# A causal depthwise convolution on TensorE: from four shifted copies of the input, five blocks in place of four

## The chip, the core and the metric

The kernel runs on one core of a Trainium2 chip. The metric is the device time of one execution in microseconds; before the change it was 1351.64 us (median of 3 runs, 1346.49 to 1356.22). Engines: TensorE (PE, with its weight loads as PEld) multiplies matrices from SBUF into PSUM, VectorE (DVE), ScalarE (ACT) and GpSimd (POOL) work element by element, SyncE (SP) only issues DMAs. ScalarE and GpSimd issue DMAs too; an issue stands in the engine's own order of instructions.

## The reference

One step of a two-layer decoder for 512 prompt tokens and 8 sample tokens, 1,024 channels. Layer 0 mixes by attention and pooling, layer 1 by a Conformer convolution; each has a mixture of 16 experts and a gated embedding behind it. The change is in the convolution of layer 1:

```
def conformer_conv(h, hist, w_in, w_dw, b_dw, ln_g, ln_b, w_out):
    a, g = jnp.split(h @ w_in, 2, axis=-1)
    u = a * jax.nn.sigmoid(g)
    up = jnp.concatenate([hist.astype(u.dtype), u], axis=1)
    y = lax.conv_general_dilated(up, w_dw[:, None, :].astype(up.dtype), window_strides=(1,), padding='VALID',
                                 dimension_numbers=('NWC', 'WIO', 'NWC'), feature_group_count=D_CONV) + b_dw
    y = jax.nn.silu(layernorm(y, ln_g, ln_b))
    return y @ w_out, up[:, -CONV_HIST:]
```

Each channel has its own filter of 31 taps over time. Everything is float32. The time also holds the other layer, the experts and the outputs, which the change leaves as they are.

## The kernel before

Channels lie on the 128 partitions, in 8 blocks (m = 0 to 7) of 128 channels; tokens lie along the free dimension: 512 of the prompt (`TP`) and 8 samples (`TS`).

**Input projection.** For each block, TensorE makes the gate and the value (`cg` and `ca`, L2065, two records for each float32 product), VectorE scales (L1941), ScalarE takes the sigmoid (L1309), and VectorE multiplies into `cu` (L1946 to L1953), which holds a block's 30 zeros of padding and 512 tokens. In between VectorE already runs 13 taps (`EARLY`) of the blocks that it convolves itself. ScalarE rounds the output weights in four halves (`output_high`, L1302), the last two behind the last sigmoid.

**Convolution.** Blocks 0 to 3 (`CONV_DVE` = 4) run on VectorE, 31 instructions over 512 tokens each (L1925, L1927). Blocks 4 to 7 run on TensorE in two steps. In the first (`quad_products`, L2597) 32 products, each of 32 partitions (32 channels) by 128 columns (these channels at 4 neighbouring taps), go into four PSUM banks, 8 groups of four taps one behind the other; four products run side by side in four groups of rows. Their weights are diagonal tables that GpSimd makes (L905). ScalarE copies the four banks to SBUF (L942). In the second (`fold_quads`, L2609) 16 products with pieces of the identity add the four taps, each moved by its own number of tokens; they have 128 rows and 32 columns of weights, four side by side in four groups of columns. ScalarE drains the result with the bias (L1320). TensorE runs the first step of the next block ahead of the fold of the block at hand.

**Behind it.** TensorE turns the last rows for two outputs (`crow`, `csrow`, L2020), VectorE adds the blocks, and the layer norm, the output projection and the experts of layer 1 follow. Meanwhile SyncE loads weights into a ring of six slots of 2 MB: as soon as the last `ca` is done, it issues the first two loads of the experts (L601).

**PSUM.** A list of jobs (`dense_plan`) gives the order of the fills. A job takes two banks, four jobs stand at once, and TensorE waits before a fill for the drain of the job four places ahead (`fill_wait`).

**Layer 0's routing.** TensorE turns the tokens into rows (`rows`), ScalarE scales and stores each of the five pieces to DRAM by a DMA of its own (L1140, L1143), and VectorE chooses the experts, for which TensorE forms ranks (`rank`, L2350) and a table.

Of the kernel before, what the change touches and what calls it, by code (L numbers as in the profile page):

```python
# [5 lines left out]
ALU = mybir.AluOpType  # L6
# [6 lines left out]
P = 128  # L13
D = 1024
# [31 lines left out]
CONV_DVE = 4  # L46
GATHERS = 3
MULT = 1.0 / D
# [51 lines left out]
def dense_plan():  # L100
# [6 lines left out]
    def moe(layer):  # L107
# [3 lines left out]
        order.extend(("rows", (layer, i), "act") for i in range(NRT))  # L111
        order.append(("rank", layer, "dve"))
# [50 lines left out]
def decoder_step(nc, a, out):  # L163

    with ExitStack() as ctx:
# [38 lines left out]
        wdw = sb("wdw", [P, KT, CW])  # L204
# [21 lines left out]
        fold = sb("fold", [P, 32])  # L226
        arena, arena_r = sb_parts("arena", [P, 16100])
# [139 lines left out]
        own_rows = ar(2, D)  # L367
        ch_rows = shaped(arena[0:120, ar.at:ar.at + 2 * D], (2, D))
        diags = [ar(4 * QUADS, 32) for _ in range(2)]
        csig = ar(2, T)  # L370
        c_row, cs_row = own_rows[0:CHIST, 0, :], own_rows[0:TS, 1, :]
        cprod = ar(TS * CW)
# [30 lines left out]
        s_hist, s_upz, s_cuz = sem("s_hist"), sem("s_upz"), sem("s_cuz")  # L403
# [32 lines left out]
        s_cin = sem("s_cin")  # L436
        s_csig, s_cu = sem("s_csig"), sem("s_cu")
        s_diag, s_dused = sem("s_diag"), sem("s_dused")
        s_acc, s_xc, s_lnx, s_silu = sem("s_acc"), sem("s_xc"), sem("s_lnx"), sem("s_silu")
        s_accsum = sem("s_accsum")  # L440
# [224 lines left out]
        def _(pool):  # L665
# [38 lines left out]
            for g in range(4):  # L704
                link(pool.affine_select(out=fold[:], in_=fold[:], compare_op=ALU.not_equal, fill=1.0, base=-32 * g,
                                        pattern=[[-1, 32]], channel_multiplier=1))
            link(pool.memset(one[:], 1.0))
# [84 lines left out]
            for layer in range(2):  # L792
# [96 lines left out]
                if layer == 0:  # L889
# [3 lines left out]
                    for g in range(2):  # L893
                        pool.dma_start(ch_rows[:, g, :], hs[g]).then_inc(s_cin, 16)
                    h_wait(pool, "ple0", KT - 1)
                    pool.memset(cu[:, :, 0:CPAD], 0.0).then_inc(s_cuz, 1)

                    def quad_weights(m):
# [1824 lines left out]
```

## Time and profile before

| | us |
|---|---|
| median of 3 runs (lowest, highest) | 1351.64 (1346.49, 1356.22) |
| the profiled execution | 1350.1 |
| its span from the first to the last instruction | 1348.4 |
| TensorE busy | 1267.9 (94%) |
| VectorE busy | 1012.1 (75%) |
| ScalarE busy | 714.2 (53%) |
| GpSimd busy | 249.2 (18%) |

The shares are means over stages with different limits; the convolution is a stretch of about 45 us at 810 to 854 us of the span. TensorE's products overlap in its pipeline, so a busy TensorE is not one at its peak. A product in float32 shows as two records. The mean granted clock of TensorE was 0.981 of its full speed.

### The profile page before, as it was taken

What the parts mean: (1) busy time and instruction counts of PE and PEld (TensorE: products, weight loads), DVE (VectorE), ACT (ScalarE), POOL (GpSimd) and SP (SyncE); (2) the same over time, 40 slices, a digit from 0 to 9 for tenths busy, and PEclk for the clock granted to TensorE, in tenths of its full rate; (3) what the DMA queues carried; (4) which work ended last, traced back from release to release, by engine and by line L of the source; (5) the groups of instructions that cost most, each with busy time, mean ns of one, the idle gap of its engine ahead of it and who ended that gap; (6) DMA issues with size and microseconds to landing.
All of it is one profiled execution on the core that took longest, in us unless ns stands there. A gap on an engine that the chain in (4) does not pass through costs nothing.

```text
span 1348.4 us, 16970 instructions
## 1 busy us (share of the span) xinstructions
PE 1267.9 (94%) x6599; PEld 1007.8 (75%) x6600; DVE 1012.1 (75%) x1025; ACT 714.2 (53%) x661; POOL 249.2 (18%) x259
## 2 busy tenths in 40 slices
PE   7999999979999999998999999997999999999897
PEld 5885455967788788776778884597778878887676
DVE  3698656367988888885746999845799888997664
ACT  4001564354688777773740013534577877886464
POOL 2231354001123322210001001100212322220000
PEclk9998999999999999999999999999999999999997
DMA  9879263164899999985460003016599999997301
GB/s 340 307 264 365 95 250 128 64 251 157 315 371 354 323 369 376 369 329 208 150 249 1 1 0 126 8 63 239 189 338 389 360 333 381 394 376 273 147 1 64
DMA packets 121719, 314.13 MB, mean 233 GB/s; under 512 B 9036, under 2 KB 9696, under 8 KB 119584
## 3 DMA queue, kind: packets, MB, share of 16 engines
q1 hardware_dynamic: 105806, 251.94, 51.3%
q0 software_dynamic: 13616, 56.54, 11.6%
q10 hardware_dynamic: 2234, 4.75, 0.9%
q8 instruction: 46, 0.75, 0.2%
q14 instruction: 17, 0.14, 0.0%
HBM read 304.20 MB, written 26.70 MB: 245 GB/s over the span
## 4 chain that ended last, share of the span: by engine, by line
PE 45%; DVE 4%; DMA 2%; ACT 2%; issue 1%; POOLq 0%; SPq 0%; DVEq 0%; PEldq 0%; ACTq 0%
PE ps L2065 9%; PE ps L2377 6%; PE ps L2379 6%; PE ps L2378 6%; PE ps L2300 3%; PE ps L2020 3%; PE ps L2531 2%; PE ps L2532 2%; PE ps L2533 2%; PE ps L2597 2%; DMA ring<-in_w_gate_e 2%; PE ps L2609 1%; PE ps L2028 1%; PE ps L2644 1%; PE ps L2543 1%
## 5 line engine op out<-in xcount | busy, mean ns | idle before, releaser
L2378 PE MATMUL ps<-ring_parts,arena_parts 128*128 128x512 f32 x768 | 299.6, 390 | 0.0
L1748 DVE TENSOR_TENSOR ring_parts<-ring,arena_parts 128x2048 fp32r<-128x2048 f32 x96 | 219.1, 2290 | 36.6 <-ACT arena_parts L1162 35.5
L1748 DVE TENSOR_TENSOR ring_parts<-ring,xnT_parts 128x2048 fp32r<-128x2048 f32 x96 | 218.4, 2289 | 33.2 <-ACT xnT_parts L1162 31.8
L1162 ACT ACTIVATE arena_parts<-ring 128x2048 fp32r<-128x2048 f32 x96 | 182.4, 1915 | 79.4 <-PE ps L2379 41.4
L1162 ACT ACTIVATE xnT_parts<-ring 128x2048 fp32r<-128x2048 f32 x96 | 182.5, 1916 | 73.8 <-PE ps L2379 52.7
L2065 PE MATMUL ps<-xnT,ring 128*128 128x260 f32 x896 | 198.2, 383 | 3.1 <-DVE arena L1433 1.6
L2065 PEld LDWEIGHTS ps<-xnT,ring 128*128 128x128 f32 x896 | 169.7, 190 | 31.0 <-issue 2.7
L2377 PE MATMUL ps<-arena_parts 128*128 128x512 f32 x384 | 154.2, 402 | 13.4 <-DVE arena_parts L1752 5.3
L2378 PEld LDWEIGHTS ps<-ring_parts,arena_parts 128*128 128x128 f32 x768 | 144.8, 189 | 28.9
L2377 PE MATMUL ps<-xnT_parts,arena_parts 128*128 128x512 f32 x384 | 152.9, 398 | 7.0 <-DVE arena_parts L1752 4.5
L2379 PE MATMUL ps<-arena_parts 128*128 128x512 f32 x384 | 150.9, 393 | 0.0
L2379 PE MATMUL ps<-xnT_parts,arena_parts 128*128 128x512 f32 x384 | 149.9, 390 | 0.0
L824 POOL DMA_INDIRECT y_rows<-arena,tab_i x32 | 65.1, 2035 | 457.8 <-ACT arena L1174 418.7
L819 POOL DMA_INDIRECT arena<-x_rows,tab_i x32 | 73.5, 2296 | 136.1 <-issue 69.8
L2020 PE MATMUL ps<-ident,arena 128*128 128x128 f32 (+6 forms) x613 | 84.2, 283 | 15.2 <-DMA arena<-in_x_prompt 7.1
L1927 DVE SCALAR_TENSOR_TENSOR arena<-arena,wdw 128x512 f32<-128x512 f32 x120 | 93.2, 777 | 4.9 <-DVE arena L1953 0.2
L2020 PEld LDWEIGHTS ps<-ident,arena 128*128 128x128 f32 (+6 forms) x613 | 74.3, 146 | 28.3 <-issue 7.7
L2377 PEld LDWEIGHTS ps<-arena_parts 128*128 128x128 f32 x384 | 72.6, 189 | 29.6 <-issue 11.2
L2377 PEld LDWEIGHTS ps<-xnT_parts,arena_parts 128*128 128x128 f32 x384 | 72.1, 188 | 23.9 <-DVE arena_parts L1752 5.5
L2379 PEld LDWEIGHTS ps<-arena_parts 128*128 128x128 f32 x384 | 72.2, 188 | 16.9
L2379 PEld LDWEIGHTS ps<-xnT_parts,arena_parts 128*128 128x128 f32 x384 | 72.1, 188 | 15.7
L2300 PE MATMUL ps<-arena_parts,ring_parts 128*128 128x260 f32 x448 | 76.1, 283 | 0.0
(351 smaller groups left out, 1864.5 us busy)
## 6 DMA issues: line engine op xcount, KB each, us to landing
ring<-in_w_gate_e SPq DMA_DIRECT2D x32, 2048.0 KB, 18.0
ring<-in_w_up_e SPq DMA_DIRECT2D x32, 2048.0 KB, 16.6
ring<-in_w_down_e SPq DMA_DIRECT2D x32, 2048.0 KB, 18.4
ring<-in_w_ple_gate SPq DMA_DIRECT2D x4, 2048.0 KB, 8.1
ring<-y_rows SPq DMA_DIRECT2D x16, 512.0 KB, 7.4
ring<-in_w_in_c SPq DMA_DIRECT2D x4, 2048.0 KB, 9.0
ring<-in_w_in_ab SPq DMA_DIRECT2D x3, 2048.0 KB, 44.8
x_rows<-arena ACTq DMA_DIRECT2D x10, 416.0 KB
```

What stands on the lines that cost most here:

```text
L819: pool.indirect_dma_start(xg[:, e % GATHERS, :], None, x_rows[layer], bass.IndirectOffsetOnAxis(ap=tab_i[:, 0, e * BLK:e * BLK + 1], axis= ...
L824: pool.indirect_dma_start(y_rows[layer], bass.IndirectOffsetOnAxis(ap=tab_i[:, 1, e * BLK:e * BLK + 1], axis=0), yo[:, e % 2, :], None, bo ...
L1162: nc.scalar.activation(high[hu0 % 4], unit(n)[:, at:at + HU], ACT.Copy).then_inc(s_hi, 1)
L1748: v.tensor_tensor(w_lo, w, high[hu0 % 4].bitcast(F32), ALU.subtract).then_inc(s_lo, 1)
L1927: link(v.scalar_tensor_tensor(y, x, tap, y, ALU.mult, ALU.add))
L2020: return nc.tensor.transpose(dst, src, ident[0:n, 0:n])
L2065: ins = mm(s[:, half, 0:HALF], w[:, k, :], x[:, half * HALF:(half + 1) * HALF], start=(k == 0), stop=(k == n - 1))
L2300: ins = mm(s[:, half, 0:HALF], w, x[:, half * HALF:(half + 1) * HALF], start=start and not n, stop=stop and n == 2)
L2377: mm(ps[:, bank, :], x, w, start=start, stop=False)
L2378: mm(ps[:, bank, :], x, w_lo, start=False, stop=False)
L2379: return mm(ps[:, bank, :], x_lo, w, start=False, stop=stop)
L2531: mm(s[:, 0, :], hi[:, k, cols], gx_hi[:, k, :], start=(k == 0), stop=False)
```

## The change

VectorE convolves three blocks (`CONV_DVE` = 3) and TensorE five (3 to 7). For each of TensorE's blocks, ScalarE issues 16 DMAs inside SBUF (`shift_copies`): for each group of 32 channels they put four copies of `cu`, each moved by one more token, on the four groups of 32 partitions of a tile of 540 columns. One product of 128 rows then covers four taps of 32 channels at once, with 32 columns of weights, and 8 of them, added up in PSUM, are the whole convolution of these channels; four groups of channels go side by side into four groups of columns. The fold, the four banks and their copies by ScalarE are gone. There are three sets of copies (`shifted`): one in the arena, one in `xnT`, and one in the rest of `xnT` and the gate's buffer. The second may only be written after the last `ca`, the third after the last `cu`, and the first and second again after block 3's and block 4's products.

The weights in the new arrangement are made once, in layer 0: 16 small products behind `rows` and ahead of `rank`, drained by ScalarE in five pieces into `tri` and `after`, which are free by then. The rest makes room: `cprod` moves into `sq`, two output rows into other buffers (ScalarE's wait for their stores moves from k = 0 to k = 6), and three semaphores are merged into others.

```diff
-CONV_DVE = 4
+CONV_DVE = 3
+NSH = 4 * QUADS
+SHIFT = TP + 28
+QB = KT - CONV_DVE
...
+        wq = [t[:, at:at + NSH] for t in (tri, after) for at in range(0, P, NSH)]
...
+        if not layer:
+            order.append(("wq", 0, "act"))
...
-    order += [("convp", (CONV_DVE, i), "act") for i in range(2)]
-    for m in range(CONV_DVE, KT):
-        order += [("convp", (m + 1, i), "act") for i in range(2)] if m + 1 < KT else []
-        order += [("conv", m, "act")]
+    order += [("conv", m, "act") for m in range(CONV_DVE, KT)]
...
-        quads = [flat_x[:, 2048 * i:2048 * (i + 1)].rearrange("p (a b) -> p a b", a=4) for i in range(2)]
+        shifted = [[first_shifted[:, g, :] for g in range(4)],
+                   [flat_x[:, g * SHIFT:(g + 1) * SHIFT] for g in range(4)],
+                   [flat_x[:, g * SHIFT:(g + 1) * SHIFT] for g in (4, 5, 6)] + [flat_csig[:, 0:SHIFT]]]
...
                         if k >= 2:
                             pool.wait_ge(s_dused, k - 1)
-                        if k < 2:
-                            pool.memset(diags[k][:, 0, :], 0.0)
-                        pool.tensor_tensor(diags[k % 2][:, 1:, :], fold[:].unsqueeze(1).broadcast_to([P, CW, 32]),
-                                           wdw[:, m, :].unsqueeze(2).broadcast_to([P, CW, 32]), ALU.mult
+                        pool.tensor_tensor(diags[k % 2], fold[:].unsqueeze(1).broadcast_to([P, NSH, 32]),
+                                           wq[k].unsqueeze(2).broadcast_to([P, NSH, 32]), ALU.mult
                                            ).then_inc(s_diag, 1)
...
+                if not layer:
+                    s = drain_wait(act, "wq", 0)
+                    by_block = s[:, 0, 0:QB * NSH].rearrange("p (g m r) -> p m g r", g=4, m=QB)
+                    for m in range(QB):
+                        ins = nc.scalar.activation(wq[m].rearrange("p (g r) -> p g r", g=4), by_block[:, m], ACT.Copy)
+                    ins.then_inc(s_drained["act"], 1)
...
+                def shift_copies(m):
+
+                    k = m - CONV_DVE
+                    act.wait_ge(s_cu, KT if k == 2 else m + 1)
+                    if k >= 3:
+                        act.wait_ge(s_dused, k - 2)
+                    flat_cu = cu.rearrange("p k c -> p (k c)")
+                    for j in range(4):
+                        at = m * (CPAD + TP) + j - 1
+                        for g in range(4):
+                            act.dma_start(shifted[k % 3][g][32 * j:32 * j + 32, :],
+                                          flat_cu[32 * g:32 * g + 32, at:at + SHIFT]).then_inc(s_shift[k % 3], 16)
+
...
+                    if m == CONV_DVE + 1:
+                        shift_copies(CONV_DVE)
                     if m >= 5:
                         output_high(m - 5)
                 output_high(3)
...
+                act.wait_ge(s_filled, JOBS[("ca", KT - 1)][0] + 1)
+                shift_copies(CONV_DVE + 1)
+                shift_copies(CONV_DVE + 2)
                 for m in range(CONV_DVE, KT):
-                    quad_sums(m)
-                    if m > CONV_DVE:
-                        folded(m - 1)
-                folded(KT - 1)
+                    if m + 3 < KT:
+                        shift_copies(m + 3)
+                    folded(m)
...
+                if not layer:
+                    s = fill_wait(pe, "wq", 0)
+                    pe.wait_ge(s_drained["dve"], JOBS[("taps", 0)][2])
+                    for g in range(4):
+                        for j in range(4):
+                            ins = mm(s[32 * j:32 * j + 32, 0, g * QB * QUADS:(g + 1) * QB * QUADS].rearrange(
+                                         "p (m r) -> p m r", m=QB), ident[:, 32 * g:32 * g + 32],
+                                     wdw_padded[:, CONV_DVE:KT, j::4], start=True, stop=True)
+                    filled(ins)
...
                     k = m - CONV_DVE
-                    s = [fill_wait(pe, "convp", (m, i)) for i in range(2)]
-                    pe.wait_ge(s_cu, m + 1)
+                    s = fill_wait(pe, "conv", m)
                     pe.wait_ge(s_diag, k + 1)
-                    taps4 = diags[k % 2].rearrange("p (r j) c -> p r (j c)", j=4)
+                    pe.wait_ge(s_shift[k % 3], 256 * (k // 3 + 1))
                     for r in range(QUADS):
                         for g in range(4):
-                            rows = slice(32 * g, 32 * g + 32)
-                            ins = mm(s[g // 2][:, g % 2, :], taps4[rows, r, :], cu[rows, m, 4 * r + 2:4 * r + 2 + TP],
-                                     start=(r == 0), stop=(r == QUADS - 1), tile_position=(32 * g, 0))
+                            ins = mm(s[32 * g:32 * g + 32, 0, :], diags[k % 2][:, QUADS * g + r, :],
+                                     shifted[k % 3][g][:, 4 * r:4 * r + TP], start=(r == 0), stop=(r == QUADS - 1))
...
-                    for j in (3, 2, 1, 0):
-                        for g in range(4):
-                            ins = mm(s[32 * g:32 * g + 32, 0, 3 - j:TP], ident[:, 32 * j:32 * j + 32],
-                                     quads[m % 2][:, g, 0:TP - 3 + j], start=(j == 3), stop=(j == 0),
-                                     skip_group_check=True)
...
                 for m in range(CONV_DVE, KT):
-                    if m + 1 < KT:
-                        quad_products(m + 1)
-                    fold_quads(m)
+                    quad_products(m)
```

What stands on ScalarE from the last sigmoid (`L1309`) to the two output rows, before the change: the last two halves of the output weights, the copies of the four banks into `xnT`, and the drains of the four blocks (`L1320`).

```order
L1309 ACTIVATE arena<-arena 128x520 [waits s_drained_dve]
L1302 ACTIVATE ring_parts<-ring 128x2048 [waits s_wland1,s_filled]
L1302 ACTIVATE ring_parts<-ring 128x2048
L942 ACTIVATE xnT<-ps 128x1024 [waits s_filled] x4
L1320 ACTIVATE arena<-ps,prm 128x512 [waits s_filled]
L942 ACTIVATE xnT<-ps 128x1024 [waits s_filled] x2
L1320 ACTIVATE arena<-ps,prm 128x512 [waits s_filled]
L942 ACTIVATE xnT<-ps 128x1024 [waits s_filled] x2
L1320 ACTIVATE arena<-ps,prm 128x512 [waits s_filled] x2
L942 ACTIVATE arena<-ps 30x1024 [waits s_filled]
```

The same place of the changed kernel, from the last sigmoid (now `L1333`) on: block 4's 16 copies into `xnT`, and the first of block 5's.

```order
L1333 ACTIVATE arena<-arena 128x520 [waits s_drained_dve]
L1326 ACTIVATE ring_parts<-ring 128x2048 [waits s_wland1,s_filled]
L1326 ACTIVATE ring_parts<-ring 128x2048
L1317 DMA xnT<-arena 32x540 [waits s_cu,s_filled]
L1317 DMA xnT<-arena 32x540 x15
L1317 DMA xnT<-arena 32x540 [waits s_cu]
```

And what follows block 5's copies there: block 6's into the arena, the drain of block 3 (`L1342`), block 7's copies, and the other drains.

```order
L1317 DMA arena<-arena 32x540 [waits s_dused,s_cu]
L1317 DMA arena<-arena 32x540 x15
L1342 ACTIVATE arena<-ps,prm 128x512 [waits s_filled]
L1317 DMA xnT<-arena 32x540 [waits s_dused,s_cu]
L1317 DMA xnT<-arena 32x540 x15
L1342 ACTIVATE arena<-ps,prm 128x512 [waits s_filled] x4
```

The eight copies of banks have gone, 64 of the 80 DMA issues stand behind the last half of the output weights (the other 16, block 3's, behind the fifth sigmoid), and each drain stands behind the issues ahead of it.

TensorE in the convolution before the change, from the last projection product to block 4's fold: two product rounds (`L2597`), then the fold (`L2609`), which waits for ScalarE's copies.

```order
L2065 MATMUL ps<-xnT,ring 128x260 x15
L2597 MATMUL ps<-arena 128x512 [waits s_cu,s_diag,s_drained_dve]
L2597 MATMUL ps<-arena 128x512 x31
L2597 MATMUL ps<-arena 128x512 [waits s_dused,s_cu,s_diag,s_drained_dve]
L2597 MATMUL ps<-arena 128x512 x31
L2609 MATMUL ps<-xnT,ident 32x512 [waits s_dused,s_drained_act]
L2609 MATMUL ps<-xnT,ident 32x512 x3
L2609 MATMUL ps<-xnT,ident 32x511 x4
L2609 MATMUL ps<-xnT,ident 32x510 x4
L2609 MATMUL ps<-xnT,ident 32x509 x4
```

The same place after it: the rounds of blocks 3 and 4 and the first products of block 5 (`L2629`).

```order
L2089 MATMUL ps<-xnT,ring 128x260 x15
L2629 MATMUL ps<-arena 32x512 [waits s_shift0,s_diag,s_drained_dve]
L2629 MATMUL ps<-arena 32x512 x31
L2629 MATMUL ps<-xnT,arena 32x512 [waits s_dused,s_shift1,s_diag,s_drained_dve]
L2629 MATMUL ps<-xnT,arena 32x512 x31
L2629 MATMUL ps<-xnT,arena 32x512 [waits s_dused,s_shift2,s_diag,s_drained_dve]
```

Each round now waits for its copies (`s_shift0` to `s_shift2`) in place of `cu`, and no fold stands between two rounds.

## Rows read from the trace of the kernel before

**Rows 1.** The chain of waits through the convolution: start us, length us, what

```profile
809.79 7.12 PE ps L2597 x64
...
817.31 7.18 PE ps L2597 x64
...
824.78 3.63 PE ps L2609 x32
...
846.87 7.05 PE ps L2609 x64
853.92 1.85 PE ps L2020 x16
```

**Rows 2.** Timeline of VectorE: start, length, line, operation, count, idle before with releaser

```profile
827.17 0.55 DVE L1925 TENSOR_SCALAR arena<-arena,wdw,prm 128x512 f32<-128x512 f32 x1
827.75 23.59 DVE L1927 SCALAR_TENSOR_TENSOR arena<-arena,wdw 128x512 f32<-128x512 f32 x30
```

**Rows 3.** Timeline of GpSimd, the third weight table

```profile
816.98 2.12 POOL L905 TENSOR_TENSOR arena<-fold,wdw 128x992 f32<-128x992 f32 x1 [101.51 <-PE ps L2597]
```

**Rows 4.** Timeline of ScalarE: fifth and sixth sigmoid, output weights' last halves

```profile
765.89 0.64 ACT L1309 ACTIVATE arena<-arena 128x520 f32<-128x520 f32 x1 [13.29 <-DVE arena L1941]
780.02 0.64 ACT L1309 ACTIVATE arena<-arena 128x520 f32<-128x520 f32 x1 [13.49 <-DVE arena L1941]
...
808.61 3.69 ACT L1302 ACTIVATE ring_parts<-ring 128x2048 fp32r<-128x2048 f32 x2
```

**Rows 5.** ScalarE's DMA issues in time: first, fifth, thirteenth, layer 0's first store

```profile
0.86 0.40 ACTq L930 DMA_DIRECT2D arena<-in_norm_mix  x1
...
2.85 1.30 ACTq L931 DMA_DIRECT2D arena<-in_norm_final  x1
...
6.97 0.45 ACTq L937 DMA_DIRECT2D arena<-in_w_dw  x1
...
283.98 0.32 ACTq L1143 DMA_DIRECT2D x_rows<-arena  x1
```

**Rows 6.** Timeline of SyncE, the second of the two expert loads issued there

```profile
810.23 0.58 SPq L601 DMA_DIRECT2D ring<-in_w_up_e  x1
```

**Rows 7.** DMA issues in 850 to 862 us: count, KB each, median us to landing

```profile
out_conv_prompt<-arena POOLq DMA_DIRECT2D x1, 120.0 KB, 2.2
```

**Rows 8.** Stretches: length, busy (count) per engine, TensorE's clock, DMA share, GB/s

```profile
820.00:822.00 2.00, 2.00 (x24) 1.13 (x20) 1.93 (x3) 0.00 (x0) 0.00 (x0) 1.00 1.08 392
822.00:824.00 2.00, 2.00 (x24) 0.93 (x16) 1.82 (x6) 0.00 (x0) 0.00 (x0) 1.00 0.25 86
```

**Rows 9.** DMA queues (q1 SyncE, q10 ScalarE), 286:288, then 292:294: packets, MB, share

```profile
q10 hardware_dynamic: 1, 0.00, 0.5%
...
q1 hardware_dynamic: 186, 0.43, 54.0%
q10 hardware_dynamic: 110, 0.40, 49.0%
```

**Rows 10.** Stretches with gaps of TensorE, and with a lower clock, as in rows 8

```profile
936.60:940.60 4.00, 0.02 (x1) 0.00 (x0) 3.83 (x7) 3.11 (x2) 0.00 (x0) 1.00 0.92 366
...
941.90:948.70 6.80, 4.83 (x15) 3.82 (x15) 6.00 (x11) 3.71 (x2) 3.07 (x2) 0.50 0.48 170
...
1097.60:1100.20 2.60, 0.07 (x2) 0.05 (x1) 2.60 (x3) 2.60 (x2) 0.00 (x0) 1.00 1.04 393
...
641.50:644.50 3.00, 3.00 (x8) 2.32 (x9) 2.27 (x4) 3.00 (x7) 0.00 (x0) 0.51 1.07 371
```

**Rows 11.** Timelines of TensorE, ScalarE and VectorE around layer 0's ranks

```profile
286.07 1.03 PE L2028 MATMUL ps<-wpool,ones 128*128 128x256 f32 x4
289.38 0.41 PE L2350 MATMUL ps<-arena,before 104*104 104x80 f32 x2 [2.28 <-DVE arena L1694]
...
290.34 0.32 ACT L1147 ACTIVATE arena<-arena 104x20 f32<-104x20 f32 x2 [0.38 <-ACT arena L1140]
...
297.90 0.17 DVE L1721 TENSOR_REDUCE arena<-arena 104x5 f32<-104x20 f32 x1
```

More of the change, by code:

```diff
@@ L203, in decoder_step @@
         prm = sb("prm", [P, N_PRM])
-        wdw = sb("wdw", [P, KT, CW])
+        wdw_padded = sb("wdw", [P, KT, CW + 1])
+        wdw = wdw_padded[:, :, 1:CW + 1]
         wpool = sb("wpool", [P, 4, P])
@@ L366, in decoder_step @@
         acc = ar(KT, T)
-        own_rows = ar(2, D)
+        first_shifted = ar(4, SHIFT)
         ch_rows = shaped(arena[0:120, ar.at:ar.at + 2 * D], (2, D))
-        diags = [ar(4 * QUADS, 32) for _ in range(2)]
+        diags = [ar(NSH, 32) for _ in range(2)]
+        flat_csig = arena[:, ar.at:ar.at + 2 * T]
         csig = ar(2, T)
-        c_row, cs_row = own_rows[0:CHIST, 0, :], own_rows[0:TS, 1, :]
-        cprod = ar(TS * CW)
+        cprod = sq[:].rearrange("p a b -> p (a b)")[:, 0:TS * CW]
         swished_hi = [arena_r[:, at:at + T] for at in [10480 + T * k for k in range(5)] + [7360 + T * k for k in range(3)]]
         flat_x = xnT[:].rearrange("p k t -> p (k t)")
-        quads = [flat_x[:, 2048 * i:2048 * (i + 1)].rearrange("p (a b) -> p a b", a=4) for i in range(2)]
+        shifted = [[first_shifted[:, g, :] for g in range(4)],
+                   [flat_x[:, g * SHIFT:(g + 1) * SHIFT] for g in range(4)],
+                   [flat_x[:, g * SHIFT:(g + 1) * SHIFT] for g in (4, 5, 6)] + [flat_csig[:, 0:SHIFT]]]
+        c_row, cs_row = flat_csig[0:CHIST, 0:D], flat_x[0:TS, 6 * T:6 * T + D]
         y_tok = shaped(arena[:, 3112:3112 + 5 * D], (5, D))
@@ L435, in decoder_step @@
         s_gpf, s_gpart, s_gsig = sem("s_gpf"), sem("s_gpart"), sem("s_gsig")
-        s_cin = sem("s_cin")
         s_csig, s_cu = sem("s_csig"), sem("s_cu")
         s_diag, s_dused = sem("s_diag"), sem("s_dused")
+        s_shift = [sem(f"s_shift{i}") for i in range(3)]
         s_acc, s_xc, s_lnx, s_silu = sem("s_acc"), sem("s_xc"), sem("s_lnx"), sem("s_silu")
-        s_accsum = sem("s_accsum")
         s_spdone = sem("s_spdone")
@@ L902, in quad_weights @@
                             pool.wait_ge(s_dused, k - 1)
-                        if k < 2:
-                            pool.memset(diags[k][:, 0, :], 0.0)
-                        pool.tensor_tensor(diags[k % 2][:, 1:, :], fold[:].unsqueeze(1).broadcast_to([P, CW, 32]),
-                                           wdw[:, m, :].unsqueeze(2).broadcast_to([P, CW, 32]), ALU.mult
+                        pool.tensor_tensor(diags[k % 2], fold[:].unsqueeze(1).broadcast_to([P, NSH, 32]),
+                                           wq[k].unsqueeze(2).broadcast_to([P, NSH, 32]), ALU.mult
                                            ).then_inc(s_diag, 1)
                     pool.wait_ge(s_filled, JOBS[("chist", 1)][0] + 1)
-                    pool.wait_ge(s_drained["dve"], JOBS[("taps", 0)][2])
+                    pool.wait_ge(s_drained["act"], JOBS[("wq", 0)][2])
                     for m in range(CONV_DVE, KT):
@@ L1312, in _ @@
                 output_high(3)
-                def quad_sums(m):
-                    for i in range(2):
-                        copy_out("convp", (m, i), quads[m % 2][:, 2 * i:2 * i + 2, :], lambda s: s)
                 def folded(m):
@@ L1341, in _ @@
                     act.wait_ge(s_lnx, k + 1)
+                    if k == 6:
+                        act.wait_ge(s_out, 16 * n_out[0])
                     nc.scalar.activation(xnT[:, k, :], acc[:, k, :], ACT.Silu, bias=prm[:, LN_B + k:LN_B + k + 1],
@@ L1344, in _ @@
                     act.wait_ge(s_silu, k + 1)
-                    if not k:
-                        act.wait_ge(s_out, 16 * n_out[0])
                     nc.scalar.activation(swished_hi[k], xnT[:, k, :], ACT.Copy).then_inc(s_mhi, 1)
@@ L2576, in _ @@
                         continue
-                    pe.wait_ge(s_cin, 32)
+                    pe.wait_ge(s_hist, 48)
                     for i in range(2):
```

22 lines of the change are left out of this document (9 added, 13 removed).

## The prediction

> **What bounds the stage now.** I read the chain of waits through the convolution first. It runs on TensorE without a break: the first product round of block 4 starts at 809.79 us, takes 7.12 us and is followed by 0.40 us of issue, so one block's round costs 7.52 us (817.31 less 809.79); each fold adds 3.63 us, the last two together 7.05; the transposes that end the stage start at 853.92 [rows 1]. So four rounds and four folds take 44.13 us, and nothing but TensorE's own work stands in that stretch. VectorE would be nearly as late: after block 2 of its own it spends 0.55 and 23.59 us on block 3, until 851.34 [rows 2]. So one block less on VectorE alone would buy little, and shorter work on TensorE alone no more than the 2.6 us between 851.34 and 853.92. The change does both, and the stage can only be judged by what its TensorE will wait for.
>
> **Part 1, TensorE's work.** A block is now 32 products with 128 rows and 32 columns of weights over 512 columns, four groups side by side: the very shape of the folds, of which 64 records (32 products of two records) take 7.05 us [rows 1]. With the 0.40 us of issue that today's rounds show behind them, 7.45; I take 7.52, the step that rounds have. Five blocks: 37.60 us in place of 44.13, so the transposes would start at 809.79 + 37.60 = 847.39, a gain of 6.5 us, if nothing is waited for. The work behind them is as before. VectorE ends its taps 24.1 us earlier, at about 827.2, and then only follows the blocks' drains; it stays hidden. The weight tables are five of GpSimd's in place of four, 2.1 us each (one ran from 816.98 [rows 3]); each of the last three may start when the block two before it is done, a whole 7.52 us before it is needed, so they cost nothing; if that cover were gone, 2.1 us each.
>
> **Part 2, the copies.** Each block needs 16 copies of 32 x 540 floats (69,120 B), issued on ScalarE. Block 3's go out after the fifth sigmoid, at 765.89 + 0.64, and ScalarE has nothing else to do until 780.02 [rows 4]: 13.5 us for 16 issues. Free, unless an issue costs over 0.84 us. Block 4's come behind the last two halves of the output weights, which end at 808.61 + 3.69 = 812.30 [rows 4], so they start 2.5 us after TensorE has begun block 3. Block 3 ends at 817.31. That is the place that decides.
>
> How fast are 16 copies? No row shows a copy from SBUF to SBUF, nor 16 issues of one kind in a row, so I bound the pace. An issue in steady state takes 0.32 us [rows 5]. Thirteen small ones at the program's start go from 0.86 to 7.42, 0.50 each, beside SyncE's own issues [rows 5]. Here SyncE issues its two loads by 810.81 [rows 6] and is then silent, so I am nearer to the first: 0.35 us, 5.6 us a block, bounds 0.32 and 0.50. The worst single issue took 1.30 us [rows 5]; it is the price of a rival. From issue to landing I take the 2.2 us of the quiet 120 KB store [rows 7].
>
> By this alone block 4 lands at 812.30 + 5.6 + 2.2 = 820.1. But SyncE's two loads of 2 MB are still moving: 392 GB/s in 820 to 822 with the DMA engines full, and 86 in 822 to 824, so until about 822.5 [rows 8]. How a ScalarE queue fares beside such loads the rows stores of layer 0 show. The first was issued at 283.98 [rows 5], and in 286 to 288 its queue moved one packet; then in 292 to 294 it had 49.0% of the engines against 54.0%, 0.40 MB in 2 us [rows 9]. So: about 4 us until the first bytes move, and then half of the engines. Block 4 so has its first bytes at 812.30 + 4 = 816.3, and its 16 x 69,120 B = 1.106 MB at 0.20 MB/us need 5.5 us: landed at about **822.0**. Bounds: 819.6 (no delay, 0.32 us a copy: 812.30 + 5.1 + 2.2) and 825.3 (the loads go first until 822.5, then 1.106 MB at 392 GB/s, 2.8 us). I take 822.0, since the stores are the same queue beside the same loads.
>
> The Trainium skill, page DMA: Bandwidth & Descriptors, section Queues, rings and completion order, has a rule that speaks against that middle value: each DMA engine turns between queues a whole packet at a time, some 9 to 17 descriptors. A copy gives an engine two rows of 2,160 B, a store of layer 0 gave it rows of 4,096 B and more of them, so by this rule the loads would keep most of the engines and the sum would come out near the upper bound, 825.3, and not at 822.0. The row's equal halves don't exclude it.
>
> **Part 3, the wait and the clock.** TensorE then stands from 817.31 to 822.0, 4.7 us, where today it has no gap over 0.4 us. After 4.0 us with 0.02 us of work, from 936.6 on, its clock was granted at 0.50 for 6.8 us, with 4.83 us of work in them; behind another gap it was 0.51 for 3.0 us, all busy; but through 2.6 us with 0.07 us of work at 1097.6 it stayed at 1.00 [rows 10]. The low level is 1.2 GHz instead of 2.4, so work in it loses half of its time: 1.5 us by the short stretch, up to 3.4 by the long one, and nothing if the clock stays. I take 1.5, since the short stretch is pure matmul work, as here.
>
> **Part 4, the blocks behind.** Block 5 starts at 822.0 + 7.52 + 1.5 = 831.0. Its copies are issued by 823.5, land by 828. Block 6's are issued by 829.1, land by 832, wanted at 838.5. Block 7's wait for block 4's products (831.0), are issued by 836.6, land by 839, wanted at 846.1. None is late; at 0.50 us a copy the last would land at 812.30 + 64 x 0.50 + 0.7 + 2.2 = 847.2, 1.1 us late. So the transposes start at 822.0 + 4 x 7.52 + 1.5 = **853.6**, against 853.92: a gain of 0.3 us out of 6.5.
>
> **Part 5, layer 0.** The new 16 products and five small drains stand before the ranking. TensorE is done at 287.10 and waits 2.28 us for VectorE there, until 289.38 [rows 11]. Sixteen products of this kind over 512 columns took 3.63 us [rows 1]; over 40 columns between 0.3 us (by columns) and 3.63 (if each has a fixed price): 0 to 1.3 us beyond the cover. I take 0, since 0.3 is by columns and the products run four abreast. ScalarE's exponentials, now at 290.34, move back by about 1 us; they are read at 297.90 [rows 11], with 7 us to spare. The other edits (a padded table, semaphores merged, the later wait for stores) are hidden by the same waits; bare, some 0.3 us.
>
> **Sum.** 1350.1 us of the profiled execution - 0.3 = 1349.8. The median of the runs shown stands 1.5 us above the profiled one, so I predict **1351 us**: the gain of TensorE is spent waiting for the first copies.
>
> **The rivals.**
> *Copies come in time.* No delay behind the loads and no fall of the clock: 819.6 + 30.1 = 849.7, 4.2 us less, 1347 us. For it: SyncE has issued only two loads, just before, and nothing is queued behind them; against: the wait of the stores. The full 6.5 us can't come, since block 4 can't land before 817.31.
> *The loads go first.* 825.3, and the longer fall of the clock: 825.3 + 30.1 + 3.4 = 858.8, 4.9 us more, 1357 us. It is the outcome of the rule named in part 2. For it: bytes moved late for the stores too; against: the equal halves in [rows 9].
> *The copy pace becomes the bound (slower).* ScalarE issues 64 copies in a row from 812.30, and if an issue, or the DMA behind it, takes long enough, TensorE waits for every block. The last block then starts at 812.30 + 64 p + 2.9, and the end is 7.52 later. It is slower by over 1% from p = 0.70 us (812.30 + 44.8 + 2.9 + 7.5 = 867.5, 13.6 us late). At p = 1.0 the loss is 33 us, 1384 us. For it: no row of the kind, and one issue of 1.30 us; against: the other 12 of the start, and 0.32.
>
> **Chances.** My forecast 0.50, copies in time 0.20, loads first 0.17, copy pace 0.10, and 0.03 for something that I don't see on the fast side. One per cent (13.5 us) is about what a measurement of this kernel can tell from no change, and the first three cases lie within it: faster by over 1% 0.03, within 1% 0.87, slower by over 1% 0.10. The mechanisms' bounds reach from 1347 to 1351 + 4.9 + 1.3 = 1358; the runs shown spread from 1346 to 1356 by themselves, so I widen by 3 us to either side: 1344 to 1361. The copy-pace case stays outside.
>
> **What would show it.** Right: block 4's products start 4 to 6 us after block 3's end, waiting for a DMA; a granted clock of 0.50 for about 3 us behind it; the other gaps are under 1 us; VectorE's taps end near 827. Wrong: a gap before every block (copy pace), none before block 4 (copies in time), a block that takes clearly more than 7.5 us at full clock (part 1), or a later ranking in layer 0.

## The result, and the profile after

| | before | after |
|---|---|---|
| median of the runs, us | 1351.2 (6 runs, 1346.5 to 1356.2) | 1364.2 (6 runs, 1360.7 to 1366.3) |
| the profiled execution, us (its span) | 1350.1 (1348.4) | 1366.3 (1364.6) |
| block 3's first product to the transposes, us | 44.13 | 52.26 |
| one expert of a compute-bound stretch, us | 17.75 to 17.80 | 18.00 to 18.06 |
| ScalarE's DMA queue, MB | 4.75 | 10.29 |

The changed kernel takes 1.0093 times as long, 95% interval 1.0071 to 1.0115: 12.6 us more, 9.6 to 15.5. I had forecast 1351 us, in a range of 1344 to 1361. Two things make up the difference. The convolution became 8 us longer where 0.3 us shorter was forecast, and the experts, which no step of the prediction looked at, became some 0.26 us longer each.

First the convolution, as it answers to [rows 1]: the timeline of TensorE in the changed kernel (start, length, line, operation, count, and the idle time before with what ended it).

```profile
815.46 7.07 PE L2629 MATMUL ps<-arena 128*32 128x512 f32 x64
832.96 9.97 PE L2629 MATMUL ps<-xnT,arena 128*32 128x512 f32 x64 [10.42 <-DMA xnT<-arena]
843.35 0.63 PE L2629 MATMUL ps<-xnT,arena 128*32 128x512 f32 x3 [0.42 <-DMA arena<-arena]
...
```

```profile
850.75 7.07 PE L2629 MATMUL ps<-arena 128*32 128x512 f32 x64 [0.32 <-PE ps L2629]
860.48 7.07 PE L2629 MATMUL ps<-xnT,arena 128*32 128x512 f32 x64 [2.66 <-DMA xnT<-arena]
867.72 1.91 PE L2044 MATMUL ps<-ident,arena 128*30 128x128 f32 x16 [0.17 <-PE ps L2629]
```

A round is 7.07 us, as forecast. Block 4 is waited for 10.42 us and not 4.7, block 7 another 2.66, both for copies; block 4's own round takes 9.97 us. ScalarE's timeline shows why, in the rows that answer to [rows 4, 5] (ACTq are its DMA issues):

```profile
771.66 10.24 ACTq L1317 DMA_DIRECT2D arena<-arena  x16
...
815.57 1.16 ACTq L1317 DMA_DIRECT2D xnT<-arena  x2
...
816.75 12.30 ACTq L1317 DMA_DIRECT2D xnT<-arena  x17
...
836.80 11.84 ACTq L1317 DMA_DIRECT2D arena<-arena  x17
848.69 0.69 ACT L1342 ACTIVATE arena<-ps,prm 128x512 f32<-128x512 f32 x1 [30.63 <-issue]
848.77 10.15 ACTq L1317 DMA_DIRECT2D xnT<-arena  x16
```

Block 3's 16 copies, with no other transfer beside them, take 10.24 us to issue: 0.64 us each. I had taken 0.35. From 815.57 the other 64 go out behind each other until 858.92, 43.35 us for 64. The drain of block 3's sums at 848.69 stood 30.63 us behind issues in the same program. Block 7's last copy lands 2 us after its issue, its products start at 860.48, and the transposes 7.24 us later. ScalarE's issues set the end of the stage.

Then the experts. In layer 0 each expert ends with a scatter on GpSimd, so the starts of three scatters give two experts. The timeline of GpSimd, before:

```profile
372.55 2.02 POOL L824 DMA_INDIRECT y_rows<-arena,tab_i  x1 [17.14 <-ACT arena L1174]
...
390.30 2.02 POOL L824 DMA_INDIRECT y_rows<-arena,tab_i  x1 [12.45 <-ACT arena L1174]
...
408.10 2.02 POOL L824 DMA_INDIRECT y_rows<-arena,tab_i  x1 [12.52 <-ACT arena L1174]
```

And after:

```profile
376.52 2.03 POOL L831 DMA_INDIRECT y_rows<-arena,tab_i  x1 [17.30 <-ACT arena L1185]
...
394.58 2.03 POOL L831 DMA_INDIRECT y_rows<-arena,tab_i  x1 [12.71 <-ACT arena L1185]
...
412.58 2.02 POOL L831 DMA_INDIRECT y_rows<-arena,tab_i  x1 [12.68 <-ACT arena L1185]
```

17.75 and 17.80 us before, 18.06 and 18.00 after, in a stretch where TensorE's own work is the limit (compute-bound). The same in the costliest groups of the two pages, before and after (busy us, then the mean ns of one):

```profile
L2378 PE MATMUL ps<-ring_parts,arena_parts 128*128 128x512 f32 x768 | 299.6, 390 | 0.0
```

```profile
L2412 PE MATMUL ps<-ring_parts,arena_parts 128*128 128x512 f32 x768 | 304.7, 397 | 0.0
```

A matmul of this largest group of the experts takes 397 ns instead of 390. The change edits no line of the experts.

The profiled run of after is the slowest of its six, and block 3 starts 5.7 us later in it than in the profiled run before. Some 3.4 us of that come from a granted clock of 0.50 to 0.67 in the four stretches of 2 us between 26 and 34 us. Five of the twelve traces of the changed code have such a fall there, and neither of the two of the code before; whether the change has a part in it is not shown.

### The profile page after: what moved, and what is told of

Its sections match the earlier page's. It is cut to its first block, busy times and chain, and to the rows that moved or that the text cites. A ratio compares the mean times of both kernels' runs of the same rounds, so it can differ in the third digit from the quotient of the medians.

```text
span 1364.6 us, 16951 instructions
## 1 busy us (share of the span) xinstructions
PE 1274.7 (93%) x6567; PEld 1005.6 (74%) x6568; DVE 988.2 (72%) x994; ACT 710.6 (52%) x659; POOL 254.9 (19%) x259
## 3 DMA queue, kind: packets, MB, share of 16 engines
q10 hardware_dynamic: 6074, 10.29, 2.6%
## 4 chain that ended last, share of the span: by engine, by line
PE 76%; DVE 11%; ACT 4%; issue 3%; ACTq 3%; DMA 2%; POOL 1%; SPq 0%; DVEq 0%
PE ps L2411 12%; PE ps L2412 12%; PE ps L2413 12%; PE ps L2089 10%; PE ps L2324 7%; PE ps L2044 5%; ACTq L1317 3%; PE ps L2565 2%; PE ps L2189 2%; PE ps L2567 2%; PE ps L2566 2%; DVE ring L1465 2%; DMA ring<-in_w_gate_e 2%; PE ps L2052 2%; PE ps L2240 1%
## 5 line engine op out<-in xcount | busy, mean ns | idle before, releaser
L2412 PE MATMUL ps<-ring_parts,arena_parts 128*128 128x512 f32 x768 | 304.7, 397 | 0.0
L2411 PE MATMUL ps<-arena_parts 128*128 128x512 f32 x384 | 155.3, 404 | 10.3 <-issue 4.0
L2411 PE MATMUL ps<-xnT_parts,arena_parts 128*128 128x512 f32 x384 | 154.6, 403 | 5.8 <-DVE arena_parts L1776 4.0
L2413 PE MATMUL ps<-xnT_parts,arena_parts 128*128 128x512 f32 x384 | 151.8, 395 | 0.0
L826 POOL DMA_INDIRECT arena<-x_rows,tab_i x32 | 76.9, 2404 | 135.7 <-DVE tab_i L1756 122.4
L2044 PEld LDWEIGHTS ps<-ident,arena 128*128 128x128 f32 (+6 forms) x613 | 74.3, 145 | 28.4 <-issue 7.9
L1951 DVE SCALAR_TENSOR_TENSOR arena<-arena,wdw 128x512 f32<-128x512 f32 x90 | 69.2, 769 | 3.9 <-DVE arena L1977 0.9
```

What stands on the lines that cost most here:

```text
L826: pool.indirect_dma_start(xg[:, e % GATHERS, :], None, x_rows[layer], bass.IndirectOffsetOnAxis(ap=tab_i[:, 0, e * BLK:e * BLK + 1], axis= ...
L1951: link(v.scalar_tensor_tensor(y, x, tap, y, ALU.mult, ALU.add))
L2044: return nc.tensor.transpose(dst, src, ident[0:n, 0:n])
L2411: mm(ps[:, bank, :], x, w, start=start, stop=False)
L2412: mm(ps[:, bank, :], x, w_lo, start=False, stop=False)
L2413: return mm(ps[:, bank, :], x_lo, w, start=False, stop=stop)
```

## The experiments

Two theories of the copies stood against each other: ScalarE's issue has a price of its own (0.64 us), or the transfers behind it are slow, since SyncE's loads or the DMA engines hold them up.

**Two queues.** Half of each block's copies (shift_half, shifts 2 and 3) on SyncE; its two expert loads stay ahead of block 4's.

```diff
-                    for j in range(4):
+                    for j in (0, 1):
...
+                if layer:
+                    shift_half(CONV_DVE)
                 for n, w in ((u0, gate), (u0 + 1, upw)):
...
+                if layer:
+                    sp.wait_ge(s_filled, JOBS[("ca", KT - 1)][0] + 1)
+                    for m in range(CONV_DVE + 1, KT):
+                        shift_half(m)
```

> The changed kernel, with half of each block's copies (shifts 2 and 3) issued on SyncE, which is silent there, and the other half on ScalarE as before. In the changed kernel 64 copies go out behind each other on ScalarE at 0.645 us each, and from block 3's start to the transposes it takes 52.3 us. Theory, the pace of one engine's issues: both engines issue at about 0.64 us side by side, so a block's copies need 5.2 us instead of 10.3, less than TensorE's 7.5. Only block 4 is waited for (1 to 4 us); the stretch takes 39 to 43 us, about 10 us less than in the changed kernel, so 1354 us or a little below. Rival, the DMA engines or their queues take one such copy per 0.64 us in all: each engine's issues slow to about 1.2 us, the stretch stays at 52 us and the time at 1364 us.

Measured: 1374.4 us, 1.0157 times the kernel before (1.0129 to 1.0186): slower than the changed kernel, which neither theory had. SyncE's timeline, and block 4 on TensorE's:

```profile
813.14 0.58 SPq L620 DMA_DIRECT2D ring<-in_w_up_e  x1
813.82 15.13 SPq L580 DMA_DIRECT2D xnT<-arena  x11
```

```profile
842.98 9.72 PE L2648 MATMUL ps<-xnT,arena 128*32 128x512 f32 x64 [23.29 <-DMA xnT<-arena]
```

Block 3's halves took 5.10 us on ScalarE and 5.67 on SyncE, but one behind the other. Block 7's went out at the same time, on SyncE and on ScalarE:

```profile
852.80 6.25 SPq L580 DMA_DIRECT2D xnT<-arena  x8
```

```profile
852.81 7.20 ACTq L1336 DMA_DIRECT2D xnT<-arena  x8
```

That is 16 copies in 7.2 us in place of 10.24, so each queue has its own issuer, though each issues more slowly beside the other (0.78 and 0.90 us). The rival, one copy per 0.64 us in all, falls. But block 4's half on SyncE stands in its queue behind 4 MB of loads, and TensorE waits 23.29 us for it. I had counted only the time that SyncE needs to issue, and not what lies ahead in the same queue.

**What an issue costs.** Five shapes in the place of the blocks' copies.

```diff
+                            if k == 1:
+                                dst, frm = dst[:, 0:270], frm[:, 0:270]
+                            if k == 2:
+                                if j:
+                                    continue
+                                dst, frm = shifted[2][g], flat_cu[:, at:at + SHIFT]
+                            if k == 3:
+                                dst = scratch[32 * i:32 * i + 32, 0:SHIFT]
+                            if k == 4 and j < 2:
+                                dst, frm = dst[0:16], frm[0:16]
+                            elif k == 4:
+                                frm = scratch[32 * i:32 * i + 32, 0:SHIFT]
```

> What a copy's issue costs by its shape; the data of blocks 4 to 7 are not those of the convolution any more. Block 3: 16 copies of 32 rows x 540 as before. Block 4: 16 of 32 x 270 columns. Block 5: 4 of 128 x 540, the same bytes in a quarter of the issues. Block 6: 16 of 32 x 540, but into DRAM. Block 7: 8 of 16 x 540, then 8 of 32 x 540 from DRAM to SBUF. If the price hangs on the bytes: 0.64, 0.32, 2.6, 0.64, then 0.32 and 0.64 us. If on the rows: 0.64, 0.64, 2.6, 0.64, then 0.32 and 0.64. If it is a fixed price of an issue: 0.64 everywhere, and 128 rows cost no more than 32. If SBUF as the destination is what costs (the stores into DRAM of layer 0 took 0.32): 0.32 for block 6 alone.

Its whole time is not compared, since from block 4 on it no longer makes the convolution. Measured, stretch by stretch for that one line (count, then ns of one: least, median, most):

```profile
L1335 ACTq DMA_DIRECT2D arena<-arena x16: 597/612/614, 767.4 to 777.0; - x16
...
L1335 ACTq DMA_DIRECT2D xnT<-arena x16: 514/613/1148, 811.3 to 821.9; - x16
...
L1335 ACTq DMA_DIRECT2D xnT<-arena x3: 603/622/623, 822.6 to 823.9; - x3
...
L1335 ACTq DMA_DIRECT2D x_rows<-arena x16: 425/447/560, 825.2 to 832.6; - x16
...
L1335 ACTq DMA_DIRECT2D xnT<-arena x8: 562/612/1678, 836.4 to 842.4; - x8
...
L1335 ACTq DMA_DIRECT2D xnT<-x_rows x8: 437/442/593, 843.0 to 846.5; - x8
```

32 x 540, 32 x 270, 128 x 540 and 16 x 540 from SBUF to SBUF: medians of 612 to 622 ns. The same 32 x 540 into DRAM 447, and from DRAM 442. So the price is one of the issue, not of bytes or rows, and it is over a third higher when both ends are SBUF. Of the cases in my expectation that is the fixed price, but lower with DRAM at either end, which none of them had. Every row on which I had bounded the pace had DRAM at one end [rows 5]. The 16 issues into DRAM went out in 7.83 us, 0.49 each, as at the program's start (0.50) and not as layer 0's single stores (0.32). So my upper bound was right for copies to DRAM, and 0.15 us an issue comes with both ends in SBUF. Why single stores are cheaper was not tried.

The Trainium skill, page Perfetto Trace Analysis, section What "DMA-bound" means, says that for a bound on the issuing engine's sequencer large descriptors are what matter. The trace differs in this case: rows of half the length cost the same 0.61 us, and four times the rows too. What counts here is how many issues there are.

**The loads behind the convolution.**

```diff
+                if layer:
+                    sp.wait_ge(s_dused, QB)
                 for n, w in ((u0, gate), (u0 + 1, upw)):
```

> The changed kernel, with SyncE's first two expert loads of layer 1 (2 MB each) held back until the last block's products are done, so that no other transfer moves beside the copies. Theory, the pace of the issues: they stay at 0.64 us each, since block 3's, which had no transfer beside them, took that too; from block 3's start to the transposes 50 to 52 us. Rival, the loads are what slowed the copies: 0.35 us each from block 4 on, block 4 lands some 8 us after block 3's start and the stretch takes 38 to 40 us.

Measured, in one execution: 51.7 us from block 3's start to the transposes. TensorE's timeline:

```profile
828.00 8.39 PE L2631 MATMUL ps<-xnT,arena 128*32 128x512 f32 x64 [5.46 <-DMA xnT<-arena]
...
838.32 0.63 PE L2631 MATMUL ps<-xnT,arena 128*32 128x512 f32 x3 [1.93 <-DMA arena<-arena]
...
```

```profile
849.63 9.52 PE L2631 MATMUL ps<-arena 128*32 128x512 f32 x64 [4.24 <-DMA arena<-arena]
859.94 7.07 PE L2631 MATMUL ps<-xnT,arena 128*32 128x512 f32 x64 [0.78 <-DMA xnT<-arena]
```

Without any load block 4 is waited for 5.46 us instead of 10.42, so the loads cost it 5 us, but blocks 5 and 6 then wait 1.93 and 4.24, and the last block starts 44.5 us after the first, against 45.0. The issues alone set the end. How the loads and the copies shared the DMA engines in the changed kernel, in 818 to 832 us:

```profile
q1 hardware_dynamic: 1513, 3.07, 74.3%
q10 hardware_dynamic: 759, 1.11, 29.0%
```

74.3% for SyncE's queue (q1) against 29.0% for ScalarE's (q10): not the equal halves of [rows 9]. ScalarE's queue was not short of work: a copy landed 6.5 us after its issue (median), against 2.0 in the quiet hole. Part 2 had weighed a rule of the Trainium skill, page DMA: Bandwidth & Descriptors, section Queues, rings and completion order: each DMA engine turns between queues a whole packet at a time, by which the loads would keep most of the engines. The trace agrees: they kept three quarters.

**Early and split.** Half on SyncE as above, and block 4's copies in the quiet hole, into a ring slot; SyncE's loads come behind block 6's copies.

```diff
+        chi_slot = slots[SLOT[UNIT[("chi", 1)]]][0]
         shifted = [[first_shifted[:, g, :] for g in range(4)],
+                   [chi_slot[:, g * SHIFT:(g + 1) * SHIFT] for g in range(4)],
...
+                    if m == CONV_DVE + 2:
+                        shift_half(act, CONV_DVE + 1, (0, 1))
...
+                if layer:
+                    for m in range(CONV_DVE, KT - 1):
+                        shift_half(sp, m, (2, 3))
```

> Both remedies at once: half of each block's copies on SyncE, and a fourth buffer (in a ring slot that is free until the output weights' second half is written, which moves behind block 4) so that block 4's copies go out in the same hole as block 3's, ahead of the end of the input projection; SyncE's expert loads come behind the copies of block 6. Theory, the pace of the issues: 32 copies for each engine, 16 of them hidden, none late: TensorE runs its five blocks without a gap, 35.5 to 38 us from block 3's start to the transposes instead of 52.3, 14 to 16 us less than in the changed kernel: 1347 to 1351 us, at or a little below the kernel before. If TensorE's own round were dearer than 7.5 us, a step above 7.6 us with no wait would show it. Rival, one copy per 0.64 us in all: 48 late copies, block 7 starts no earlier than 33 us after block 3 and the stretch takes 41 us.

Measured: 1354.7 us, 1.0014 (0.9992 to 1.0036). Blocks 3 to 6 run with gaps of 0.33 us, but block 7's half on SyncE stood behind the loads again, and TensorE waited:

```profile
848.04 9.26 PE L2641 MATMUL ps<-arena 128*32 128x512 f32 x64 [5.16 <-DMA arena<-arena]
```

So the stretch takes 43.9 us, as long as before: 8 us less than in the changed kernel, by issuing earlier and from two engines. The Trainium skill, page DMA: Bandwidth & Descriptors, section Issuing engines are not separate DMA queues, says that several engines save only the issuing time. The trace agrees, and here that time was the bound: 22 copies side by side went out in 8.8 us, 0.40 each against 0.64 from ScalarE alone.

The time stands 2 us above the kernel before, which is not clear of noise, and over 3 us above the range that I had expected. Every trace of the changed code so far had 18.0 us an expert. All of them share one thing: the padded table pushes every tensor declared behind it by 32 B, such as wpool, fold, and the arena, which holds operands of the experts' matmuls (`arena_parts` in the two lines of the experts' largest group).

**The place of the arena.** Without an instruction changed: the changed kernel with the arena 32 B further on, and the kernel before with the arena pushed to where the changed kernel has it. Both take the same line.

```diff
+        sb("spacer", [P, 8])
         arena, arena_r = sb_parts("arena", [P, 16100])
```

> The changed kernel with one more unused tensor of 8 floats a partition ahead of the arena, so that the arena stands 64 B, not 32 B, behind its place in the kernel before; no instruction changes. In the changed kernel and in all its variants so far an expert of the compute-bound stretches takes 18.03 us, in the kernel before 17.77, and a matmul of the experts 397 ns in place of 390. The padded table moved every tensor behind it by 32 B. Theory, the place of the operands in SBUF: the expert falls back to 17.77 us, and with some 20 such experts the time falls by 4 to 5 us, to 1359 or 1360 us; the convolution stays at 52 us. Rival, the place of the code in the instruction stream (the projection of layer 0 moves it): the expert stays at 18.03 us and the time at 1364 us.

> The counterpart: the kernel before, with nothing but 8 unused floats a partition ahead of the arena, which puts the arena where the changed kernel has it. Theory, the place of the operands: an expert takes 18.03 us, not 17.77, and the time rises by 4 to 5 us, to 1355 to 1357 us. Rival, the place of the code: nothing changes, 17.77 us and 1351 to 1353 us.

Measured: the changed kernel so moved 1366.9 us, 1.0125 (1.0100 to 1.0149), no better, 18.02 to 18.04 us an expert. The kernel before so moved 1356.6 us, 1.0044 (1.0018 to 1.0070), 5.9 us slower with not one instruction changed. Its scatters:

```profile
368.50 2.02 POOL L825 DMA_INDIRECT y_rows<-arena,tab_i  x1 [17.32 <-ACT arena L1175]
...
386.55 2.03 POOL L825 DMA_INDIRECT y_rows<-arena,tab_i  x1 [12.71 <-ACT arena L1175]
...
404.55 2.02 POOL L825 DMA_INDIRECT y_rows<-arena,tab_i  x1 [12.68 <-ACT arena L1175]
```

18.05 and 18.00 us. So it is the arena's address, and 64 B is not the measure. Four variants of the changed kernel move it further: sbb, 32 B, declared behind the arena (the old address again); a spacer of 8 floats replaced by one of 24 or of 56 (128 and 256 B on); sbb and wpool behind the arena (2,048 B ahead). The last three ran once each, for their traces.

```diff
-        sbb = sb("sbb", [P, SBH])
...
         arena, arena_r = sb_parts("arena", [P, 16100])
+        sbb = sb("sbb", [P, SBH])
```

> The changed kernel with the 32 B tensor sbb declared behind the arena instead of ahead of it, so that the arena stands at the very address it has in the kernel before, and nothing else changes. Moving it 32 B on slowed the kernel before from 17.77 to 18.03 us an expert, and moving it another 32 B on did not undo that. Theory, the arena's address: 17.77 us an expert again, and the time falls by the 4 to 6 us that the move cost the kernel before: 1358 to 1360 us; what is left against the kernel before, 7 to 9 us, is the convolution's 52 us. Rival, another of the moved tensors or the code: 18.03 us and 1364 us or more.

> The changed kernel with 24 unused floats a partition ahead of the arena: it stands 128 B behind its place in the kernel before. If what matters is the place within 128 B, an expert takes 17.77 us again, as at the old address; if it is the place within a longer piece, or the distance to another tensor, 18.03 us as with 32 and 64 B. The convolution stays at 52 us either way.

> The changed kernel with 56 unused floats a partition ahead of the arena, which then stands 256 B behind its place in the kernel before. At 32, 64 and 128 B an expert of the compute-bound stretches takes 18.03 to 18.06 us, at 0 B 17.77. If the place within 256 B is what counts: 17.77 us here. If it is the place within more than 256 B, or the distance to something that did not move: 18.0 us again.

> The changed kernel with sbb and the 2,048 B tensor wpool declared behind the arena, which then stands 2,048 B ahead of its place in the kernel before. If a place within 256, 512, 1,024 or 2,048 B is what counts: 17.77 us an expert. If only the old address itself, or its distance to the ring's slots or to xnT, which did not move: 18.0 us.

| the arena against its place before, B | -2,048 | 0 | +32 | +64 | +128 | +256 |
|---|---|---|---|---|---|---|
| an expert in the stretch of these scatters, us | 17.75 to 17.81 | 17.75 to 17.81 | 18.00 to 18.06 | 18.02 to 18.04 | 18.04 to 18.05 | 17.74 to 17.81 |

The old address is 643 x 256 B in each partition, as the program is laid out. At 0, +256 and -2,048 B an expert takes 17.8 us, at the places between 18.0. With the arena at its old address the changed kernel takes 1358.3 us, 1.0056 (1.0039 to 1.0073), and its scatters stand as before:

```profile
371.18 2.02 POOL L831 DMA_INDIRECT y_rows<-arena,tab_i  x1 [17.12 <-ACT arena L1185]
...
388.93 2.02 POOL L831 DMA_INDIRECT y_rows<-arena,tab_i  x1 [12.47 <-ACT arena L1185]
...
406.73 2.02 POOL L831 DMA_INDIRECT y_rows<-arena,tab_i  x1 [12.52 <-ACT arena L1185]
```

So the two losses can be told apart: the change without the move costs 7.6 us (5.3 to 9.9; its convolution takes 52.0 us), the move of 32 B alone 5.9 (2.4 to 9.5), together 13.5 against the 12.6 measured.

**Both mended.** The early and split copies with block 7's ahead of the loads too, first with the spacer of 8 floats, then with sbb behind the arena in its place.

```diff
-                    for m in range(CONV_DVE, KT - 1):
+                    for m in range(CONV_DVE, KT):
                         shift_half(sp, m, (2, 3))
```

> The early and split copies again, with two repairs: block 7's copies on SyncE stand ahead of the two expert loads (behind them they made TensorE wait 5.2 us), and the arena is put back on 64 B. Theory of the two causes (issues of 0.64 us and their queue; the place of the arena): five rounds without a wait, 37.0 us from block 3's start to the transposes against 44.1 in the kernel before, experts at 17.77 us: 1344 to 1347 us, 0.4 to 0.6% below the kernel before. If a wait remains, it is on block 7; if the experts stay at 18.03 us, 1349 to 1351.

> The early and split copies, block 7's ahead of the loads, with the arena at the address of the kernel before (in place of the 32 B spacer, sbb stands behind the arena). The copies alone gave 36.8 us from block 3's start to the transposes against 44.1, with experts at 18.03 us and the time of the kernel before. Theory: experts at 17.77 us give back what the move cost: 1343 to 1346 us, 0.4 to 0.6% below the kernel before. Rival, the address is not what slowed the experts: 18.03 us, 1349 to 1351.

Measured: 1349.7 us, 1.0000 (0.9981 to 1.0018), with the spacer, experts still at 18.0. With the arena at its old address 1341.9 us, **0.9927 (0.9913 to 0.9940)**: faster than both kernels. Its TensorE:

```profile
813.30 7.07 PE L2639 MATMUL ps<-arena 128*32 128x512 f32 x64
820.71 7.07 PE L2639 MATMUL ps<-ring,arena 128*32 128x512 f32 x64 [0.33 <-PE ps L2639]
...
842.90 7.07 PE L2639 MATMUL ps<-arena 128*32 128x512 f32 x64 [0.32 <-PE ps L2639]
850.14 1.91 PE L2054 MATMUL ps<-ident,arena 128*30 128x128 f32 x16 [0.17 <-PE ps L2639]
```

36.84 us for the five rounds, no gap over 0.33. That is 7.3 us less than before; the time fell by 9.9 (8.1 to 11.8). In the two traces the rest lies behind the transposes (492.1 us to the end against 494.5), but the three other traces of changed code with the arena at a good place have 493.4 to 497.4 there, so its cause stays open.

## Why the prediction was wrong

**What bounds the stage** and **part 1** held. Five rounds without waits take 36.84 us where 37.60 was forecast, a saving of 7.3 us and not 6.5, once nothing is waited for. VectorE's taps ended 15.9 us after block 3's start (17.4 forecast), and then it waited for drains:

```profile
829.81 1.54 DVE L1951 SCALAR_TENSOR_TENSOR arena<-arena,wdw 128x512 f32<-128x512 f32 x2
...
849.49 0.70 DVE L1992 TENSOR_TENSOR rstd<-rstd,arena 128x520 f32<-128x520 f32 x1 [16.55 <-ACT arena L1342]
```

**Part 2, the pace of the copies, failed.** "0.35 us, 5.6 us a block, bounds 0.32 and 0.50" measured 0.64 us, 10.24 us a block, above both bounds. The bounds came from issues with DRAM at one end, and I wrote myself that no row showed a copy from SBUF to SBUF. A missing row asked for a wider upper bound, not for the two nearest. Two smaller steps of the part missed as well, in opposite directions. The copies did not wait for the output weights' last half: they start 0.11 us after block 3 and not 2.5, since ScalarE's program issues on while its last operations still run. And the loads kept three quarters of the DMA engines, not half. The half was read at 292 to 294 us; from 288 to 292 us the same queue had only 37.4% and 38.6%, beside 57.0% and 64.0% for the loads. The loads cost block 4 some 5 us, but hardly any time in the end (0.6 us of the stretch), since the issues were later still.

**Part 3, the clock,** held as a range. I took 1.5 us lost after a wait of 4.7 (0 to 3.4). Block 4 lost 9.97 - 7.07 = 2.9 us after its 10.42. In the stretches of the changed kernel (the last three columns are the granted clock, the DMA share and GB/s):

```profile
823.00:833.00 10.00, 0.04 (x4) 0.07 (x7) 9.40 (x13) 0.00 (x0) 1.91 (x1) 0.61 1.07 292
833.00:839.00 6.00, 6.00 (x32) 1.62 (x36) 0.00 (x0) 0.00 (x0) 0.00 (x0) 0.51 1.08 263
839.00:843.00 4.00, 3.93 (x40) 0.96 (x31) 0.00 (x0) 0.00 (x0) 0.00 (x0) 1.00 0.81 166
```

The clock fell in the wait, to the lower level, 1.2 GHz, and came back within the round. The loss fell into time in which block 5's copies were still being issued, so it cost nothing of its own: block 5 still waits 0.42 us for a copy. The same wait of 10.3 to 10.5 us cost between 1.3 and 2.9 us in the six traces that have it; 5.46 us cost 1.3, 4.24 us 2.4 and 5.16 us 2.2; waits of 1.77 to 2.96 us cost nothing or 1.7. So in these runs the length of the wait does not give the loss.

**Part 4** ("None is late") fell with the pace. The rival *The copy pace becomes the bound* is what happened, below the point from which I had it decide: 812.30 + 64 x 0.64 + 2.9 + 7.5 = 863.7 by its own formula, 9.8 us late, where the stretch came out 8.1 us longer. Its sign, a gap before every block, showed only before blocks 4 and 7 (0.42 and 0.32 us before 5 and 6). I gave it 0.10 and left it out of the range, because its time was worked out at 1.0 us an issue and its sign counted only from 0.70. A pace between 0.50 and 0.70 us stood in no case.

**Part 5, the second failed step.** The projection of layer 0 cost what I took, nothing: TensorE's timeline with the loads held back, against [rows 11].

```profile
286.27 0.78 PE L2376 MATMUL ps<-wdw,ident 128*32 128x40 f32 x32
...
289.48 0.41 PE L2386 MATMUL ps<-arena,before 104*104 104x80 f32 x2 [1.22 <-DVE arena L1720]
```

0.78 us of products, and the wait for VectorE shrinks from 2.28 to 1.22 us; the ranking starts at 289.48 instead of 289.38. But "The other edits (a padded table, ...) are hidden by the same waits; bare, some 0.3 us" failed. It prices the padded table by the work that it adds, one memset. What the table costs is the place of the arena behind it: 5.9 us in the kernel before. With the 7.6 us of the rest alone the time was 1358 (measured) and within the range, with the arena's 5.9 alone it would have been too. Both together left it.

## What to carry to other kernels

Count the DMA issues on each engine before their bytes: 64 issues at 0.64 us set the end of this stage, whatever the DMA engines could do. Move them early or share them between engines, but never behind a large load in the same queue. And when a tensor grows, look at what stands behind it: keep the tensor that the hot matmuls read on the boundary that it had (here a multiple of 256 B), or compare an untouched stage of both traces first.

## What the runs showed that I had not expected

An issue from SBUF to SBUF takes 0.61 us whether it has 16, 32 or 128 rows, of 1,080 or 2,160 B, and 0.44 to 0.45 with DRAM at one end. Moving the arena by 32, 64 or 128 B makes a matmul of the experts' largest group 395 to 398 ns instead of 390 to 392; by 256 B it does not. Behind two 2 MB loads in the same queue, copies of 69 KB left TensorE waiting 23.29 us. Why the address matters (which operand of the matmul, which memory, or another engine's or a DMA's access to the arena) stays open: all that was moved is the whole arena.
